# Spreading the samples' B and C vectors by DMA, and re-dealing the last phase's row gathers, in a fused decoder step on one core

**Profile.** The page is one execution under the profiler, slowest core; times in us unless marked ns, Lnnn a source line. Parts: engine busy times, 40 slices in busy tenths (PEclk is TensorE's granted clock), DMA queues, the critical chain, the costliest instruction groups (busy, mean ns, idle before and its releaser), DMA issues.

```text
span 3001.7 us, 24659 instructions
## 1 busy us (share of the span) xinstructions
PE 2010.2 (67%) x8774; PEld 1195.5 (40%) x8774; DVE 1538.6 (51%) x3443; ACT 407.0 (14%) x1070; POOL 1332.5 (44%) x1197
## 2 busy tenths in 40 slices
PE   7997998869999998487666759952510135324775
PEld 3444876658665557366324435630100001000211
DVE  2434377751148677789665530226688766441001
ACT  1212222221021122122211000100000000000001
POOL 1011122200015444333456645467777777776552
PEclk9887899979999986798878879975755567556887
DMA  6543344424449777567579989998988899999784
GB/s 225 178 167 131 120 141 141 140 69 154 154 164 362 268 287 278 186 213 243 211 281 362 351 313 398 394 367 341 351 301 286 322 353 376 369 325 329 262 294 166
DMA packets 188442, 778.20 MB, mean 259 GB/s; under 512 B 22016, under 2 KB 26240, under 8 KB 178080
## 3 DMA queue, kind: packets, MB, share of 16 engines
q0 software_dynamic: 160000, 579.99, 54.3%
q1 hardware_dynamic: 17296, 173.98, 15.2%
q10 hardware_dynamic: 11024, 22.66, 2.0%
HBM read 749.02 MB, written 27.53 MB: 259 GB/s over the span
## 4 chain that ended last, share of the span: by engine, by line
PE 36%; POOL 18%; DVE 14%; DMA 11%; issue 8%; ACT 3%; ACTq 0%; POOLq 0%; DVEq 0%; SPq 0%
POOL mem L1457 18%; PE bank L2486 13%; DMA mem<-in_peer_v,mem 9%; PE bank L2745 6%; PE bank L774 4%; DVE mem L2287 3%; PE bank L2506 2%; PE bank L2665 2%; DVE mem L1934 2%; PE bank L2791 1%; DMA mem<-in_peer_u,mem 1%; PE bank L2757 1%; DVE mem L1929 1%; DVE mem L2042 1%; PE bank L2550 1%
## 5 line engine op out<-in xcount | busy, mean ns | idle before, releaser
L1457 POOL DMA_INDIRECT mem<-in_peer_u,mem x528 | 661.5, 1253 | 751.0 <-DVE mem L2287 365.5
L2745 PE MATMUL bank<-mem 128*32 128x512 f32 x2048 | 374.5, 870 | 611.0 <-DMA mem<-in_peer_v,mem 609.5
L2287 DVE CUSTOM_DVE_ANT_1 mem<-mem 128x1024 f32<-128x1024 f32 x512 | 606.2, 1223 | 295.2 <-DMA mem<-in_peer_u,mem 292.4
L1457 POOL DMA_INDIRECT mem<-in_peer_v,mem x528 | 568.2, 1076 | 314.9 <-PE bank L2745 164.8
L2486 PE MATMUL bank<-mem 128*128 128x264 f32 (+1 forms) x2688 | 630.3, 396 | 19.5 <-DVE mem L1952 16.6
L2486 PEld LDWEIGHTS bank<-mem 128*128 128x128 f32 x2688 | 526.2, 198 | 133.6 <-issue 28.7
L2745 PEld LDWEIGHTS bank<-mem 128*32 128x32 f32 x2048 | 76.7, 138 | 862.1 <-issue 858.6
L774 PE MATMUL bank<-mem 128*128 128x512 f32 x576 | 270.5, 628 | 1.2 <-issue 0.5
L774 PEld LDWEIGHTS bank<-mem 128*128 128x128 f32 x576 | 116.0, 205 | 145.6 <-issue 144.6
L2506 PE MATMUL bank<-mem 128*128 128x512 f32 x256 | 117.5, 613 | 0.0
L1445 POOL DMA_DIRECT2D out_ssm_sample<-mem x16 | 14.5, 910 | 194.1 <-DVE mem L2047 194.1
(11 more groups left out here) (322 smaller groups left out, 2237.3 us busy)
## 6 DMA issues: line engine op xcount, KB each, us to landing
mem<-in_stream SPq DMA_DIRECT2D x74, 2048.0 KB, 9.1
mem<-in_peer_u,mem POOLq DMA_INDIRECT x528, 6.3
mem<-in_peer_v,mem POOLq DMA_INDIRECT x528, 6.3
mem<-in_cache POOLq DMA_DIRECT2D x32, 256.0 KB, 5.2
mem<-in_state_ssm POOLq DMA_DIRECT2D x16, 512.0 KB, 5.7
out_ssm_sample<-mem POOLq DMA_DIRECT2D x16, 512.0 KB, 5.0
out_kv<-mem ACTq DMA_DIRECT2D x9, 512.0 KB, 10.0
mem<-in_x_prompt SPq DMA_DIRECT2D x4, 1024.0 KB, 10.6
```

The source lines that it names most:

```text
L1457: nc.gpsimd.indirect_dma_start(buf, None, ins[table], bass.IndirectOffsetOnAxis(idx, 0)).then_inc(arrived, 16)
L2287: nc.vector.tensor_tensor_reduce(u, u, hx_of(n), 1.0, 0.0, ALU.mult, ALU.add, dots[n % 2][:, k:k + 1]).then_inc(a["dot_done"], 1)
L2745: last = nc.tensor.matmul(acc[half][32 * j:32 * j + 32, :], wide[(group // 8) % 2][:, at:at + 32], row_buf[ROWS["v", i][0]][:, 512 * half: ...
```

**Timings so far.**

| | us |
|---|---|
| median of 3 runs | 3009.54 (2999.82 to 3011.47) |
| the profiled execution | 3003.46 |
| its span in the trace | 3001.7 |
| scan of pass 0 | 334 to 658.6 |
| last phase: u and v gathers, tile 2 first | 1980 to 2349 |
| last phase: pairs of tile 3's u and tile 2's v | 2349 to 2716.4 |
| last phase: v alone | 2716.4 to 2954.9, end at 3001.7 |

**Reference program.**

```
# mixer: attention (not touched) and a state-space scan with 8 groups of 4 heads
xs, B, C = split(silu(conv(x)))                    # B and C: 8 groups x 128 per token
y, h_last = ssd_scan(xs, dt, A, B, C, h0)          # for the samples, one step:
#   h = h0 * exp(dt*A) + (dt*x) outer B            h: 8 samples x 32 heads x 64 x 128
#   y = sum_n h[..., n] * C[n] + d_skip * x
# peer: 128 experts (8 heads x 16) for each of the 520 tokens
u   = peer_u[eidx]                                 # rows of 1024 values, 4 KB each
act = gelu(sum_d u[t, k, d] * x[t, d])
out = sum_k (gate * act)[t, k] * peer_v[eidx][t, k]
# then a gated projection ("ple") and a last norm
```

**Modification.** Two parts. **Part 1**, the scan of pass 0: the 128 products (256 matmul records) of `spread` go. At the start of a group PE transposes the samples' columns of B and C into `bank[2]`, 8 partitions x 256 (`turn_samples`); ACT copies them out (`keep_samples`); POOL writes these 8 KB to a DRAM scratch (`bc_spill`), waits for that, and reads the 8 KB back onto each of 128 partitions (1 MB, `bc`). `sample` is called twice a group instead of four times, with multiplications of 128 x 1024 whose operands are both in SBUF. **Part 2**, the last phase: tile 1's last 64 v are dealt over 136 u; v items gathered after the last u may use all 20 buffers; tile 2's ple heads, the PE places of `ple_turn(0)`, `ple_products(0)` and `turn_index(2)`, and ACT's `ple_square(0)` move.

```
-PLE_HEADS = {2: (0, 1, 2, 3, 5), 3: (1, 2, 3, 5, 7)}
+PLE_HEADS = {2: (2, 3, 4, 6, 7), 3: (1, 2, 3, 5, 7)}
...
-    for k in range(P):
+    left = P - EARLY
+    for k in range(P + LATE):
         order.append(("u", 2 * P + k))
-        if EARLY + k < P:
-            order.append(("v", P + EARLY + k))
-    for k in range(P):
+        order += [("v", P + EARLY + i) for i in range(left * k // (P + LATE // 2), min(left, left * (k + 1) // (P + LATE // 2)))]
+    for k in range(LATE, P):
         order.append(("u", 3 * P + k))
...
             allowed = BASE_V + SPARE + (LATE_V if at >= first_late else BASE_U if at > last_u else ())
+            if at > end_u:
+                allowed += BASE_U + LATE_U
... POOL, in the loop over g, after the decay
+                pool.wait_ge(a["bc_rows"], 2 * g + 2)
+                pool.dma_start(bc_spill[g].rearrange("(b n) -> b n", b=N_S), bc_rows).then_inc(a["bc_moved"], 16)
+                pool.wait_ge(a["bc_moved"], 32 * g + 16)
+                if g:
+                    pool.wait_ge(a["bc_free"], 2 * g)
+                pool.dma_start(bc.rearrange("p b n -> p (b n)"), bc_spill[g].partition_broadcast(P)).then_inc(
+                    a["bc_moved"], 16)
                 pool.wait_ge(a["state_new"], g + 1)
... ACT, after exps(p, g, 0)
+            def keep_samples(g):
+                act.wait_ge(a["bc_rows"], 2 * g + 1)
+                if g:
+                    act.wait_ge(a["bc_moved"], 32 * g)
+                nc.scalar.copy(bc_rows, bank[2][0:N_S, 0:256]).then_inc(a["bc_rows"], 1)
... ACT
-            ple_square(0)
             act.wait_ge(a["s_steps"], 2)
             nc.scalar.activation(gate_s, gate_s, ACT.Exp).then_inc(a["s_parts"], 1)
+            ple_square(0)
... DVE, sample(g, q); before q in 0..3, now q in 0, 1
-                dve.wait_ge(a["bc_ready"], i + 1)
-                spread = bank[2][:, :].rearrange("p (b n) -> p b n", b=4)
+                dve.wait_ge(a["bc_moved"], 32 * g + 32)
+                spread = bc[:, :, P * q:P * q + P]
                 for half in range(2):
-                    last = nc.vector.tensor_tensor(new[:, half, part], spread, other, ALU.mult)
+                    last = nc.vector.tensor_tensor(new[:, half], spread, other, ALU.mult)
... PE
+            def turn_samples(g):
+                if g:
+                    pe.wait_ge(a["bc_rows"], 2 * g)
+                for j in range(2):
+                    last = nc.tensor.transpose(bank[2][0:N_S, P * j:P * j + P], xc[g % 2][:, 2 + j, 0:N_S], ident)
+                last.then_inc(a["bc_rows"], 1)
... PE, after the passes
-                if group == IN_PASS - 32 + 8:
+                if group == IN_PASS - 32 + 5:
                     ple_turn(0)
-                if group == IN_PASS - 32 + 12:
+                if group == IN_PASS - 32 + 10:
                     ple_products(0)
-            turn_index(2)
+                if group == 28:
+                    turn_index(2)
```

More of the change, by code:

```diff
@@ L2034, in sample @@
                     link(nc.vector.tensor_tensor(xdt_s, xs, s_head[:, 2 * g:2 * g + 2, 0:8], ALU.mult))
-                i = 4 * g + q
-                part = slice(4 * (q % 2), 4 * (q % 2) + 4)
-                dve.wait_ge(a["bc_ready"], i + 1)
-                spread = bank[2][:, :].rearrange("p (b n) -> p b n", b=4)
+                dve.wait_ge(a["bc_moved"], 32 * g + 32)
+                spread = bc[:, :, P * q:P * q + P]
                 for half in range(2):
-                    other = old[:, half, part] if q >= 2 else \
-                        xdt_s[:, half, part].unsqueeze(2).to_broadcast([P, 4, P])
-                    last = nc.vector.tensor_tensor(new[:, half, part], spread, other, ALU.mult)
+                    other = old[:, half] if q else xdt_s[:, half].unsqueeze(2).to_broadcast([P, N_S, P])
+                    last = nc.vector.tensor_tensor(new[:, half], spread, other, ALU.mult)
                 last.then_inc(a["bc_free"], 1)
-                dve.wait_ge(a["bc_free"], i + 1)
-                if q == 1:
+                dve.wait_ge(a["bc_free"], 2 * g + q + 1)
+                if q == 0:
                     dve.wait_ge(a["state_decayed"], g + 1)
@@ L2084, in ssd @@
                         beside(SSD_MARK + 4 * g + 2)
-                    else:
-                        sample(g, 0)
                     units_of(p, g, 1)
@@ L2089, in ssd @@
                     if p == 0:
-                        sample(g, 1)
+                        sample(g, 0)
                     units_of(p, g, 2)
                     if p == 0:
-                        sample(g, 2)
-                        sample(g, 3)
+                        sample(g, 1)
                     else:
@@ L2541, in weigh @@
                 last.then_inc(a["acs_ready"], 1)
-            def spread(g, q):
-                i = 4 * g + q
-                if i:
-                    pe.wait_ge(a["bc_free"], i)
-                for b in range(4):
-                    at_b = 4 * (q % 2) + b
-                    last = nc.tensor.matmul(bank[2][:, P * b:P * b + P],
-                                            xc[g % 2][:, 2 + q // 2, at_b:at_b + 1].to_broadcast([P, P]),
-                                            m.c(C_IDENT), start=True, stop=True)
-                last.then_inc(a["bc_ready"], 1)
+            def turn_samples(g):
[4 more added lines that the diff above has]
+                last.then_inc(a["bc_rows"], 1)
             def chunk_products(p, g, k):
@@ L2598, in ssd @@
                     weigh(p, g, 0)
-                    if p:
+                    if p == 0:
+                        turn_samples(g)
+                    else:
                         beside(SSD_MARK + 4 * g)
```

28 lines of the change are left out of this document (13 added, 15 removed).

**Outcome.** Faster: a run takes 2.5% less time than it did.

The changed kernel takes 2928.51 us (median of 4 runs, 2923.24 to 2935.20) against 3004.68 us (4 runs, 2995.17 to 3011.47) for the kernel before: a ratio of 0.975, 95% interval 0.9711 to 0.9789, or 76 us (63 to 87). The forecast was 2912, with a range of 2876 to 2962. Direction and range hold; the gain was put at 94 us on the profiled execution, where the two profiles differ by 80.2 us (spans 3001.7 and 2921.5). One part of that sum, 30 us for the first stretch of the last phase, is almost wholly missing.

A forecast was written before the change was run, and what follows sets the result against it. No engine was near full overall: the scan was held by a PE-DVE chain of waits, the last phase by POOL's gathers and waits. Gains of 20 + 30 + 44 = 94 us off 3003.5 gave 2909.5, plus 3: 2912 us (2876 to 2962).

The forecast's parts named there:

- Scan, -20 us: Scan of pass 0: the spreads' share of the chain of waits goes, a gain of 20 us (0 to 36).
- The decay beside DVE: Scan: by the rule, DVE's new multiplications meet POOL's decay in one group only, making the gain 3.8 us smaller.
- The circle of transfers: Scan: POOL's chain of store, loads, decay, write and read takes 30.4 us within 35.4, so the transfers are hidden.
- Rivals 2: Scan: the broadcast read lands late, at 18 us, making the scan 25 us slower; 2958 us, chance 0.11.
- rival 4: Scan: a broadcast read of 30 us or more loses 109 us; 3041 us, deciding from a 24.5 us landing; chance 0.04.
- First stretch, -30 us: First 369 us of the last phase: 30 of POOL's 36.5 us of waits for DVE go (10 to 36).
- Middle, 0: Middle 367.4 us of the last phase: keeps its order, so no gain.
- v alone, -44 us: Last phase's stretch of v alone: 20 buffers cut it from 238.5 to 190 us, less 5 given back (25 to 64).
- Rival 1: Last phase: gathers are bound by DMA, not waits; first stretch gains 27 us, last 25; 2934 us, chance 0.15.
- Rival 5: Last phase: waits saved in the first stretch return in the middle, scan's gain goes too; about 2997 us, chance 0.02.

The follow-up runs named there:

- c3: The changed kernel with the multiplications of the samples' step over one sample of eight (128 columns in place of 1024): 2898.32 us.
- b2: The changed kernel with the decay of the samples' state done by ACT instead of POOL, as 16 copies a group: 2899.79 us.
- c1: The changed kernel with POOL's read of 8 KB onto 128 partitions issued three times, each after the last one's landing: 2938.46 us.
- a1: The kernel before with part 1 alone (B and C spread by transfers), the last phase as before: 2980.71 us.
- a3: The kernel before with one edit of part 2: v gathered after the last u may use all 20 buffers: 2952.09 us.
- b1: The changed kernel with DVE's searches for top keys dealt between the quarters of a head's dots instead of ahead of all 16: 2896.05 us.

**Why the prediction was right, and where not.**

1. **Scan, -20 us: right, slightly large.** 16 us. What the chain of waits held of the spreads was here a good measure, 61 us of busy time and waits a bad one; c3 shows DVE behind them.
2. **The decay beside DVE: right in place and size.** The forecast said that by the rule (the Trainium skill, "SBUF — State Buffer", "Who interferes with whom") a multiplication meets a decay in the last but one group only, for 3.8 us. It did, at 603.90: 6.95 us for two where the other fifteen pairs take 2.4, so 4.6 us. The trace agrees with the rule. 20 less 4.6 is near the 16 measured, but no run shows that this is where the missing 4 went. b2 shows that the same blocking, most of it at other DVE operations, was worth 25 us of the changed kernel's scan. In the kernel before such stretched operations stand too, one of them in the earlier trace rows; what they cost there wasn't tested. I had read the row and costed the blocking only for the new operations.
3. **The circle of transfers: right that it hides, 5 us too long.** The read landed in 4.9 us, not 6.9, and the store's landing cost 5.3 us of idle time, not 9.17. Rivals 2 and 4 did not come; c1 shows where a later read begins to cost, at some 9 us.
4. **First stretch, -30 us: wrong.** The step that failed: "about 8 v are issued among the 16 u of each head, which gives DVE some 8 x 1.25 us more for each". That is so for the heads that had no v: of the six waits of before, of 8.2, 6.2, 4.4, 2.1, 11.0 and 4.6 us, the last four stood there, 22.0 us, and 7.5 are left. The late start, 8.2 us in the first head, went too. But the first heads had 16 v and now have 8. The second head is the one with the longest search, 17.7 us in one piece, and ten u buffers covered it for 20 gathers before and for 15 after: its wait rose from 6.2 to 15.8 us. And DVE, no longer held up by `x_row`, came to its rows while they landed late, which made 10.8 us of new waits; the forecast said "the dots start when the rows are there" and took it that they would be. So 22.7 us of waits went and 20.3 came, all of these in the second head: 36.5 became 34.1. The term measured is some -3 us, near the scatter.
5. **Middle, 0: right**, though the profile pair shows -10. Kernels with the old order run it in 352 to 354 us too (a1 and a3). It varies between 350 and 365 us over the profiles of kernels that issue the same gathers there.
6. **v alone, -44 us: right**, 42.4 in the profiles, and 41 in the profile of a3 (43 by its ratio). The rate of 383 GB/s was guessed between two rows; 371 came. Why it isn't 409 stands below.
7. **The runs.** 5 us of the 80 between the two profiles are there before the scan begins: the first state load is at 300.9 us before and at 296.0 after, in code that is the same. Of the rest, some 6 us lie between the end of the scan and the last phase. No experiment tells whether these are the change's; the scatter of the runs is as large. The terms of the forecast that came, 14 to 16 us of the scan and 42.4 of the v alone, with 1.5 in the first stretch, make about 59 of the 80 us; the other 21 are these 11 and the 10 of the middle. That the time came as near to 2912 as it did is in part luck.

Rival 1 (bound by DMA) was half right. The v alone run at a DMA share of 1.02, and its 25 us gain was too little only because the rate was not 350. Rival 5 named the wrong carrier: the first stretch's waits did not move to the middle, they moved within the first stretch. Two slips in the rivals' sums changed nothing here: the landing from which rival 4 decides is 25.0 us, not 24.5, and rival 5, which leaves the 44 us of the v alone, gives 2962, not 2997.

**What to carry to other kernels.**

Spreading filler work evenly over a queue takes it from where it was as well as giving it to where it lacked: count both, head by head, against the longest single piece of work of the engine that frees the buffers. Cut that piece first (b1: 37 us for moving a few lines), then deal. And ask what that engine itself was waiting for: 10.8 of the 34 us that the profile put down to DVE were rows still on their way. A run-ahead through more buffers is worth the waits that it covers, and can be had as soon as the other users of the buffers are done.

**What the runs showed of the hardware.**

**A dot on DVE shuts out a gather on POOL until it ends.** Both read SBUF. The gather takes 0.94 us alone and ended 0.82 us after the last of the dots that it met: 10.85 us beside nine of 1.21 us, 6.06 us beside as many of half the columns. If all time over 0.94 us is this, it costs POOL 277.3 - 254 x 0.94 = 39 us of its busy time in the middle stretch of the changed kernel, and 73 of 271 in the first: an estimate, and an upper bound. The Trainium skill ("SBUF — State Buffer", "Who interferes with whom") says that the descriptors of a DMA from GpSimd can be starved by DVE's two-port modes, and that `tensor_tensor` did not do this; the dot here, a custom operation with two inputs in SBUF, does.

**A gather of 64 rows takes the DMA engines as long as one of 128.** The samples' 16 gathers, whose rows are the 64 of the samples, against the stretches ahead of and behind them in the changed kernel (columns as in the earlier trace rows):

```profile
2675.00:2770.00 95.00, 60.14 (x293) 17.97 (x297) 13.39 (x24) 7.21 (x14) 65.97 (x68) 0.79 1.02 387
2770.00:2795.00 25.00, 22.86 (x87) 4.70 (x79) 1.60 (x3) 2.78 (x5) 18.90 (x21) 0.93 1.00 233
2795.00:2875.00 80.00, 60.55 (x300) 14.27 (x298) 6.93 (x13) 7.49 (x12) 56.98 (x59) 0.90 1.01 395
```

The view of that window in 40 slices reads 190 to 230 GB/s in most of them, about half of 409. So 16 x 256 KB take 20 us instead of 10, and 72.76 MB / 409 + 10 = 188 us is an estimate of the least that this stretch can take; it took 198.5 with 17.8 us of waits, a part of them hidden. The Trainium skill ("DMA: Bandwidth & Descriptors", "The descriptor swizzle") gives partitions 0 to 63 of a 128-partition transfer to engines 0 to 7 and the others to 8 to 15; if a gather of 64 rows kept to that map, half of the engines would do its work. The trace speaks against the other half standing idle: the share of the 16 engines is 1.00 in the row of 233 GB/s as in the rows around it, so it is the packets that take longer. What slows them no run here tested. That two samples' items in one gather of 128 rows would save 10 us is an estimate from these rows, and wasn't tried.

**409 GB/s into one core's SBUF** is held for 25 us at a time, as the row of 2040 to 2060 had it:

```profile
2700.00:2725.00 25.00, 14.36 (x80) 3.18 (x80) 0.00 (x0) 0.00 (x0) 18.91 (x21) 0.80 1.03 409
2725.00:2750.00 25.00, 14.87 (x94) 4.34 (x92) 1.29 (x2) 1.53 (x2) 18.91 (x21) 0.86 1.03 409
```

The limit of about 358 GB/s from HBM to SBUF that the prediction weighed (the Trainium skill, "DMA: Bandwidth & Descriptors", "Where 436 GB/s comes from") did not hold here, where one core runs alone: by it the stretch of v alone takes 203 us at best, and it took 198.5 with the dip inside.
